# A 16-partition matmul of a decoder kernel's max scores is made a 128-partition one

**Profiler page.** How to read it: one execution, slowest core, us unless ns; L and a number is a source line. 1 busy time by engine, 2 the same in 40 slices (tenths; PEclk the granted TensorE clock), 3 DMA queues, 4 the chain that set the end, 5 groups by cost and what they waited for, 6 DMA issues and landing times.

```text
span 483.9 us, 7261 instructions; the slowest of 8 cores (476.8 to 483.9 us)
## 1 busy us (share of the span) xinstructions
PE 463.9 (96%) x2910; PEld 376.7 (78%) x2910; DVE 310.8 (64%) x458; ACT 227.9 (47%) x371; POOL 178.2 (37%) x97
## 2 busy tenths in 40 slices
PE   6899999999999999997999999999999999999975
PEld 4879998788778798787999999999999665333311
DVE  2877847899999968879799986565463254212000
ACT  3936645775566464157487776544442134101000
POOL 0221423113303303153499999876774300000000
PEclk9899999999999899999899999999999999999998
DMA  7994620241221020238976776666566999999994
GB/s 140 342 317 173 225 87 1 87 117 43 82 88 59 30 88 1 88 114 281 324 253 249 260 238 228 238 252 219 219 254 216 302 327 347 347 341 349 341 324 173
DMA packets 17105, 98.78 MB, mean 204 GB/s; under 512 B 2064, under 2 KB 4512, under 8 KB 5808
## 3 DMA queue, kind: packets, MB, share of 16 engines
q1 hardware_dynamic: 17040, 98.31, 59.7%
q10 hardware_dynamic: 32, 0.02, 0.0%
HBM read 98.04 MB, written 0.28 MB: 203 GB/s over the span
## 4 chain that ended last, share of the span: by engine, by line
PE 86%; DMA 8%; DVE 4%; issue 1%; SPq 0%; ACT 0%; POOL 0%; DVEq 0%
PE ps L1323 23%; PE ps L1324 10%; PE ps L1508 8%; DMA raw<-tiles 8%; PE ps L1212 3%; PE ps L1214 3%; PE ps L1213 3%; PE ps L1249 3%; PE ps L1280 3%; PE ps L1228 3%; PE ps L1229 2%; PE ps L1230 2%; PE ps L1310 2%; PE ps L1281 2%; PE ps L1295 2%; PE ps L1279 2%
## 5 line engine op out<-in xcount | busy, mean ns | idle before, releaser
L456 POOL TENSOR_TENSOR w_lo<-raw,w_hi 128x768 fp32r<-128x768 f32 (+3 forms) x47 | 126.2, 2688 | 75.5 <-ACT w_hi L532 74.9
L532 ACT ACTIVATE w_hi<-raw 128x2048 fp32r<-128x2048 f32 x47 | 89.5, 1910 | 36.7 <-PE ps L1324 32.0
L794 DVE TENSOR_TENSOR w_lo<-raw,w_hi 128x1280 fp32r<-128x1280 f32 (+3 forms) x47 | 80.3, 1710 | 28.0 <-ACT w_hi L532 28.0
L1323 PE MATMUL ps<-xg_hl,w_hi 128*128 128x384 f32 x256 | 76.3, 370 | 3.0 <-DVE xg_hl L1028 2.5
L1323 PE MATMUL ps<-r_hl,w_hi 128*128 128x384 f32 x256 | 74.3, 364 | 0.0
L1324 PE MATMUL ps<-xg_hl,w_lo 128*128 128x192 f32 x256 | 65.1, 254 | 0.0
L1324 PE MATMUL ps<-r_hl,w_lo 128*128 128x192 f32 x256 | 64.4, 252 | 0.0
L476 POOL TENSOR_TENSOR k_hl<-c_n,k_hl 64x512 fp32r<-64x512 f32 x16 | 20.5, 1280 | 96.8 <-ACT k_hl L605 95.2
L1323 PEld LDWEIGHTS ps<-xg_hl,w_hi 128*128 128x128 f32 x256 | 48.9, 191 | 3.5 <-DVE xg_hl L1028 2.8
L1324 PEld LDWEIGHTS ps<-xg_hl,w_lo 128*128 128x128 f32 x256 | 49.8, 195 | 0.0
L1324 PEld LDWEIGHTS ps<-r_hl,w_lo 128*128 128x128 f32 x256 | 48.9, 191 | 0.0
(11 more groups left out here) (247 smaller groups left out, 966.2 us busy)
## 6 DMA issues: line engine op xcount, KB each, us to landing
raw<-tiles SPq DMA_DIRECT2D x88, 1024.0 KB, 9.8
x_in<-x SPq DMA_DIRECT2D x2, 512.0 KB, 8.5
x_in<-x SPq DMA_DIRECT2D x1, 768.0 KB, 11.7
h<-x SPq DMA_DIRECT2D x1, 768.0 KB, 16.3
hk<-ext SPq DMA_DIRECT2D x2, 384.0 KB, 7.7
raw<-tiles SPq DMA_DIRECT2D x2, 256.0 KB, 9.8
ctemp<-consts SPq DMA_DIRECT2D x1, 480.0 KB, 9.3
raw<-tiles SPq DMA_DIRECT2D x1, 384.0 KB, 10.2
```

Of the source, the lines that this page charges most:

```text
L456: G.tensor_tensor(w_lo[split_slot(t)][:, c], raw[raw_slot(t)][:, c], w_hi[split_slot(t)][:, c].bitcast(F32), ALU.subtract).then_inc(lo_poo ...
L532: A(w_hi[split_slot(t)][:], raw[raw_slot(t)][:], ACT.Copy).then_inc(w_hi_ready, 1)
L794: V.tensor_tensor(w_lo[split_slot(t)][:, c], raw[raw_slot(t)][:, c], w_hi[split_slot(t)][:, c].bitcast(F32), ALU.subtract).then_inc(lo_dve, 1)
L1323: mm(dst, st_hi, mv, start=start, stop=False)
```

**Starting point.**

| | before |
|---|---|
| times of two runs, us | 554.26, 485.2 (median 519.73) |
| profiled execution, us | 485.73 |
| span of its slowest core, us | 483.9 (all cores 476.8 to 483.9) |
| mean granted TensorE clock of the cores | 0.986 to 0.993 |
| TensorE matmuls (PE) busy | 463.9 us, 96% |
| VectorE (DVE) busy | 310.8 us, 64% |
| ScalarE (ACT) busy | 227.9 us, 47% |
| GpSimd (POOL) busy | 178.2 us, 37% |
| chain that ended last | PE 86%, DMA 8%, DVE 4% |
| of it, lines L1279, L1280, L1281 | 2%, 3%, 2% |

**Reference program.**

```python
def _fox_attention(h, w_in, b_f, g_q, g_k, w_out):
    ...
    log_f = jax.nn.log_sigmoid(proj[..., 3 * hw:].astype(jnp.float32)
                               + b_f.astype(jnp.float32))
    c = jnp.cumsum(log_f, axis=1).transpose(0, 2, 1)
    ...
        s = jnp.einsum('bqhd,bkhd->bhqk', q[:, t0:t1], k[:, :t1]).astype(jnp.float32) * scale
        s = s + c[:, :, t0:t1, None] - c[:, :, None, :t1]
        mask = np.arange(t1)[None, :] <= np.arange(t0, t1)[:, None]
        s = jnp.where(mask, s, -jnp.inf)
        p = jax.nn.softmax(s, axis=-1).astype(v.dtype)
        outs.append(jnp.einsum('bhqk,bkhd->bqhd', p, v[:, :t1]))
```

**Modification.** The picking matmul reads all 128 partitions of the identity's column and of `negc_r`. VectorE clears `negc_r` on all partitions once near the start, by a copy from the zeroed warm-up tile, and the copy of the gate's sums into rows 0 to 15 waits for that. The columns, the number of matmuls and the sums are the same.

```diff
-            V.memset(warm_up[:], 0.0).then_inc(warm_ready, 1)
+            V.memset(warm_up[:], 0.0).then_inc(cleared, 1)
+            dve.wait_ge(cleared, 1)
+            V.tensor_copy(negc_r[:], warm_up[:, 0:T]).then_inc(cleared, 1)
...
             dve.wait_ge(gate_vstep, 4)
+            dve.wait_ge(cleared, 2)
             V.tensor_copy(negc_r[0:HEADS, :], g_c[:]).then_inc(negc_ready, 1)
...
-            pe.wait_ge(warm_ready, 1)
+            pe.wait_ge(cleared, 1)
...
-                    pick = ident_r[0:HEADS, hd:hd + 1].to_broadcast([HEADS, P])
+                    pick = ident_r[:, hd:hd + 1].to_broadcast([P, P])
...
-                    mm(dst, pick, negc_r[0:HEADS, 0:keys_n], start=False, stop=False)
+                    mm(dst, pick, negc_r[:, 0:keys_n], start=False, stop=False)
```

More of the change, by code:

```diff
@@ L331, in build @@
         landed = [sem(f"landed{s}") for s in range(N_SLOTS)]
-        rstd_step, warm_ready = sem("rstd_step"), sem("warm_ready")
+        rstd_step, cleared = sem("rstd_step"), sem("cleared")
         consts_landed, start_landed = sem("consts_landed"), sem("start_landed")
```

**Estimate beforehand.** TensorE was taken to set the pace in the first attention, with VectorE limiting the gain: four pairs at 0.6 us and four at 1.5 us, 8.4 us less a little for waits, from 485.2 to 477.5 us, range 473 to 482.

**Outcome.** Faster: a run takes 0.78% less time than it did.

The kernel after took 482.17 us (median of 13 runs), the kernel before 485.24 us (12 runs): a ratio of 0.9922, 95% interval 0.9898 to 0.9946. Measured a second time, after gave 481.73 us against 485.92 us, ratio 0.9886 (0.9825 to 0.9947). So the medians lie 3.1 and 4.2 us apart, and by the ratios the change gains 0.8 and 1.1%. The prediction was 477.5 us with a range of 473 to 482: a gain came, but about half of the 7.7 us that was forecast.

What follows compares the result with a forecast made beforehand.

Steps and rivals of the forecast that it cites:

- The picking matmul's price: First attention's score blocks on TensorE: without height changes, 512 keys take 0.58 us instead of 0.97; 384 keys save 0.36 us.
- "About 12 us" for TensorE: First attention, 8 pairs: over 32 blocks of max scores TensorE's time gets about 12 us shorter.
- VectorE's room: Middle pairs: VectorE busy 19.33 of 20 us, so about 0.6 us of each pair's 1.5 us can be gained.
- VectorE's amount of work: Middle pairs: VectorE's busy time, 19.33 of 20 us, was taken to limit the saving before TensorE waits for diagonals.
- The count of pairs: First attention: four pairs gain 0.6 us and four 1.5 us, 8.4 us, less a little for waits.
- What comes later moves forward: After the first attention: work paced by TensorE, or by loads its progress releases, should just move forward.
- A lower clock as the way to end slower: Denser TensorE stretch: throttle grants less clock; 3% over the span costs about 14 us against 8 gained, ending at 491 us.

**Why the prediction was half right.**

**The main cause of the measured gain, and of its smallness.** For each of the 8 pairs of heads TensorE makes 4 blocks of max scores (a product, a pick, a mask), and VectorE makes the diagonals of the maxima that TensorE needs next. The change takes 0.39 us off each of the 32 blocks, about 12.5 us of TensorE's time. It reaches the end only in pairs 0, 6 and 7 (1.54 us, 1.57 us, and 1.26 us up to pair 7's last pick). In the five distances between pairs 1 and 6 a second chain, through VectorE and ScalarE, was already 17.05 us long, behind TensorE's 17.09 us, and held the pairs there: those five gained 0.18 us together. With GpSimd's share of a weight tile's low part held back until VectorE had made the pair's second diagonal, and nothing else changed, four of these distances went from about 17.07 to 16.2 us, the fifth from 20.50 to 19.64 us, and the kernel to 475.79 us. The same edit in the kernel before gave 486.31 us against 485.92 us, a ratio of 0.9990. That pair of runs shows both limits.

**The picking matmul's price: right, with luck in its terms.** The prediction read the 0.97 us of a block of 512 keys as holding two changes of height (from 128 partitions to 16 and back) and forecast 0.58 us without them, as 0.23 us for the product, 0.23 us for the pick and 0.12 us for the mask. It is 0.58 us, but as 0.29 us from the product's start to the pick's, 0.23 us to the mask's and 0.06 us to the next block's: two terms are off by 0.06 us and cancel, which is luck. It put the saving of a block of 384 keys at 0.36 us; it was 0.79 - 0.40 = 0.39 us. "About 12 us" for TensorE holds. That the price lies in the change of height is shown by the run that kept 16 partitions and set the picks of three blocks behind one another: with half of the excursions to the low height gone, 0.88 of the 1.54 us came back. The Trainium skill, page "TensorEngine Tiling (Array Packing)", section "Key Properties", says that a switch of the tiling mode drains TensorE. A loss at both edges, 0.39 us for the way there and back, fits that; that the pick over 16 partitions is such a switch no row shows.

**VectorE's room: the step that failed.** In a stretch of 20 us of the middle pairs VectorE was busy for 19.33 us before the change. The prediction took the other 0.67 us as "room for about 0.6 us of each pair's 1.5 us", four pairs at 0.6 us. There was no room: five distances gained 0.00 to 0.08 us each. That TensorE would come to wait for the maxima's diagonals was right (5.2 us in all after the change, none before); how soon was not. The time that is not busy lies in the small gaps between instructions and in a wait of 0.3 us for ScalarE, both parts of the chain. And the busy time is not all work: of 17.05 us a pair, 1.3 us is the second diagonal waiting behind a GpSimd instruction that starts with it (1.60 us in pairs 1 to 5, 0.28 us elsewhere).

**VectorE's amount of work: the idea behind that step was wrong too.** Each weight tile of the first layer is split into a high and a low part, and VectorE makes a share of the low one, once a pair. Halving that share in these pairs cut 0.74 us from its work (1.62 to 0.88 us) and left the distances at 17.07 us. What binds is the order: maxima, diagonals, raw keys and queries, ScalarE's squares and exponentials, sums, reciprocal, norms. Most of VectorE's work stands in that chain and counts; the low part runs beside ScalarE's squares and exponentials and does not.

**The count of pairs.** Four held pairs at 0.6 us and four free ones at 1.5 us made 8.4 us; five distances at nearly nothing and three places at 1.26 to 1.57 us make 4.55 us. With 0.6 us in each of the five it would have been 4.37 + 3.0 = 7.4 us: the room that was not there makes 2.8 us of the miss, and the fourth free pair, which was held, most of the other 1.0 us.

**What comes later moves forward: right.** From the last picking matmul to the last of the second MLP the 8 cores take 274.8 us on average before and 274.7 us after.

**A lower clock as the way to end slower: did not come true.** Between 75 and 215 us of the profiled executions the granted clock is 1.00 on all cores after the change; before it, two cores have 0.91 between 155 and 175 us, and 22.12 us instead of 20.53 us from pair 5 to pair 6. When after was measured again, two cores had such stretches too. Over all 8 cores and the runs that the ratios use, the mean clock is 0.990 in both measurements of after and 0.988 in the kernel before beside the second one.

**What to carry to other kernels.**

Price a matmul by the distance between starts around it, and look at what changes from one to the next: here a small contraction among full ones cost time at both of its edges; zero rows took that away, and a grouping of the small ones a part of it. Before a saving on the busiest engine is booked, follow one round of the loop through the other engines and add up its pieces; an engine's time that is not busy was no measure of the room here. Where one instruction takes several times as long in some rounds as in others, look for a neighbour that starts with it and ends with it: moving that neighbour by one wait gave 4.3 us, nearly as much as the change itself.

**What the runs showed of the hardware.**

A pick over 16 partitions between matmuls over 128 made its block 0.39 us longer than a pick over 128 did, whether it had 384 or 512 columns; three behind one another paid about once (0.20 us over the steps of three at 128 partitions, where three apart took 0.57 us over them). Whether 32 or 64 partitions cost the same was not tried.

A VectorE `TENSOR_SCALAR` of 128 columns took 0.28 us alone and 1.62 us beside a GpSimd `TENSOR_TENSOR` of 1.54 us that began with it; the profile counts all of it as VectorE's busy time and names no wait. The first diagonal, of 64 columns, is long too: 1.04 to 1.30 us for the first head of pairs 0 to 6, beside GpSimd's other op, and 0.25 to 0.48 us elsewhere. No run moved that op, so that it is the cause there is not shown.
